# A two-layer hybrid trunk step whose stages start on unnormalised activations

## The chip, the cores and the metric

The kernel runs on one core of one Trainium2 chip. The metric is the device time of one execution in microseconds (us). A core has a matrix engine (PE, with its weight loads PEld), a vector engine (DVE), a scalar engine (ACT), a general engine (POOL) and a queue engine (SP) that only issues DMAs. The engines run their own instruction streams in order and meet at semaphores.

## The reference

Two groups of tokens, 128 context tokens and 256 latent tokens, go through two layers with the same weights (width 1024). The kernel holds them as 384 columns. Each layer is a feed-forward block, a token-mixing block and a second feed-forward block. Each of the three begins with a normalisation, a modulation that depends on the group, and a product:

```
def rmsnorm(x, g):
    y = xf * lax.rsqrt(jnp.mean(xf * xf, axis=-1, keepdims=True) + EPS)
    return y * g

h = rmsnorm(x, norm) * (1 + sc) + sh
x = x + 0.5 * g1 * ((silu(h @ w1) * (h @ w3)) @ w2)      # feed-forward
proj = h @ w_in                                          # token mixing
```

So what a stage multiplies by its weights is x * r * w + sh, where r is one number per token (the reciprocal root), w = norm * (1 + sc) one number per channel and group, and sh one number per channel and group. Token mixing has neighbourhood, windowed and differential attention and a long convolution (hyena), whose filters a small MLP with sines makes; four gated branches are merged and multiplied by w_out. The time-step modulations (w_ada) are also products of this program.

## The kernel before

**Layout.** Activations lie with the channels on the 128 partitions: `x`, `h_hi` and `h_lo` are eight chunks of 128 channels by 384 tokens (`T`). Every weight tile (128 output channels, up to 1024 input channels) is fetched by SP into a ring of four slots (`raw`), split by ACT into a rounded part `hi` (L557) and by DVE into the remainder `lo` (L781, called "a split" below), and PE makes three matmuls per chunk: hi by h_hi, hi by h_lo, lo by h_hi (`tile`, L1278 to L1289). A tile of eight chunks is 24 matmuls of 384 columns. Results go to four PSUM banks in turn. Before a tile PE waits for its split (`lo_ready`) and for the bank's last result to be drained (`drained`).

**Stages.** `PHASES` lists them: norm, feed-forward (`up` and `down` in thirds of 8, 8 and 6 blocks), norm, mix (22 `proj` tiles, 32 `fused` gate tiles, 8 `out` tiles), norm, feed-forward; twice, then a last norm. There are seven norms, numbered k = 0 to 6. k = 1 and 4 stand ahead of a mix, k = 2, 3 and 5 ahead of a feed-forward.

**A norm** (L573, L822, L1169, L1302, L1313). While the last eight tiles of the stage ahead are added into x (`add_to_x`, two instructions per chunk, L916), ACT squares each finished chunk (L571) and POOL adds the squares up (L1175). PE then sums over the partitions (L1309), ACT takes the root (L584), DVE the reciprocal (L827) and a diagonal matrix (L829), PE spreads the result over all partitions with two matmuls (L1315, L1316), and then chunk by chunk DVE multiplies x by it (`scaled`, L856), ACT applies weight and shift (L595), DVE rounds (`h_hi`, L866), POOL takes the remainder (`h_lo`, L1189). PE starts the next stage's tiles when the first chunk's `h_lo` is there (`first_blocks`, L1331: the first four tiles of a feed-forward go chunk by chunk, the last two lagging; in a mix tiles 0 and 1 go in quarters by turns).

**Order on the engines.** Each engine's order is written out. In `down` (L919) DVE does for each of 8 tiles: one split for the tile three ahead, `add_to_x`, then the modulation products that `ADA_SHARE` puts there (two instructions of 1024 columns, L907). The last third of `down` has 3 of them at k = 1 and at k = 4, and 2 at k = 3. In `up` (L876) DVE does a split per tile, and for each pair of tiles two products of the silu with the second tile's bank (`gf`, L892, and `g_hi`, L894); the second of them frees both banks. POOL then takes `g_lo` (L1166). In the mix, `mix_plan` lays the side work between quarters of tiles (`paced`): the filter MLP (`sinmlp` 0 and 1: one small PE product, seven DVE operations L1001 to L1007, one sine on ACT L663, each), then `taps`, `tapsum`, `scale` and `filter` over the tiles up to `FILTER_TILES` = 12, then neighbourhood attention. `mix` on every engine walks that plan in order.

## Time and profile before

| What | us |
|---|---|
| Median of 3 runs (lowest, highest) | 2133.49 (2133.03, 2134.76) |
| The profiled execution: its own time | 2135.39 |
| Its span in the trace | 2133.6 |
| PE busy | 2026.4 |
| DVE busy | 1446.9 |
| ACT busy | 730.6 |
| POOL busy | 515.0 |

The span is the time from the first to the last instruction in the trace; the profiled execution's own time has 1.8 us around it. A matmul's duration in the trace overlaps the next one's, so PE's busy time is read as "when PE had work", and its rate from the distance of one start to the next.

### The profile page before, as it was taken

To read this page: it belongs to the slowest core of one execution; us is meant where nothing else is said; L and a number is where in the kernel's file an instruction comes from. 1 tells how busy PE (TensorE), PEld (TensorE's weight loads), DVE (VectorE), ACT (ScalarE), POOL (GpSimd) and SP (SyncE) were. 2 spreads that over 40 slices of the span, in tenths; PEclk is the share of its full clock that TensorE was granted. 3 is DMA by queue.
4 is the path that set the end of the run, shared out by engine and by line. 5 is a ranking of instruction groups with operands and counts; after the bars stand their busy time and mean duration, and the time that the engine had idled before them with its cause. 6 is when DMAs were issued, how large, how long until landed. Compare 5 with 4: busy or idle time off the path is not lost.

```text
span 2133.6 us, 29756 instructions
## 1 busy us (share of the span) xinstructions
PE 2026.4 (95%) x11052; PEld 1895.2 (89%) x11052; DVE 1446.9 (68%) x2274; ACT 730.6 (34%) x1127; POOL 515.0 (24%) x376
## 2 busy tenths in 40 slices
PE   6999998998899999999999999899899999999998
PEld 6999997877668989999989999888676799899998
DVE  7889897556574458888878778865657544584444
ACT  3322234233343244222342222433333423432222
POOL 2402023111124523120241111320122353320112
PEclk9999998999999999999999999899999999999999
DMA  7776663222122335656556556422211223454332
GB/s 305 255 229 227 224 213 117 83 89 70 54 73 76 102 128 177 206 188 209 195 199 201 193 185 210 149 97 92 79 62 62 75 81 108 138 179 137 128 126 81
DMA packets 82537, 309.53 MB, mean 145 GB/s; under 512 B 9428, under 2 KB 10890, under 8 KB 81536
## 3 DMA queue, kind: packets, MB, share of 16 engines
q1 hardware_dynamic: 80064, 299.36, 42.0%
q0 software_dynamic: 2368, 8.80, 1.2%
q8 instruction: 62, 1.02, 0.2%
q14 instruction: 43, 0.35, 0.1%
HBM read 305.24 MB, written 2.88 MB: 144 GB/s over the span
## 4 chain that ended last, share of the span: by engine, by line
PE 78%; DVE 14%; ACT 4%; issue 2%; DMA 0%; POOL 0%; SPq 0%; DVEq 0%; ACTq 0%; POOLq 0%
PE bank L1287 67%; DVE lo L781 3%; PE ps_br L1287 2%; PE ps_s L1496 2%; PE ps_o L1522 2%; DVE tiny L1062 1%; ACT hi L557 1%; ACT pr L709 1%; DVE areaG L1114 1%; DVE areaM L907 1%; DVE tiny L1077 1%; DVE x L916 1%; ACT areaM L595 1%; DVE areaO L839 1%; ACT prT L717 1%
## 5 line engine op out<-in xcount | busy, mean ns | idle before, releaser
L1287 PE MATMUL bank<-h_hi,hi 128*128 128x384 f32 x2400 | 842.2, 351 | 23.6 <-POOL h_lo L1189 19.2
L1287 PE MATMUL bank<-h_hi,lo 128*128 128x384 f32 x2400 | 812.2, 338 | 0.0
L1287 PE MATMUL bank<-h_lo,hi 128*128 128x384 f32 x2400 | 812.0, 338 | 0.0
L781 DVE TENSOR_TENSOR lo<-raw,hi 128x1024 fp32r<-128x1024 f32 (+1 forms) x396 | 489.4, 1238 | 208.8 <-ACT hi L557 207.3
L557 ACT ACTIVATE hi<-raw 128x1024 fp32r<-128x1024 f32 (+1 forms) x396 | 431.7, 1092 | 523.5 <-PE bank L1287 520.1
L1287 PEld LDWEIGHTS bank<-h_hi,hi 128*128 128x128 f32 x2400 | 457.6, 191 | 79.2 <-issue 51.5
L1287 PEld LDWEIGHTS bank<-h_lo,hi 128*128 128x128 f32 x2400 | 457.9, 191 | 1.4
L1287 PEld LDWEIGHTS bank<-h_hi,lo 128*128 128x128 f32 x2400 | 457.1, 190 | 0.0
L1166 POOL TENSOR_TENSOR g_lo<-areaF,g_hi 128x384 f32 x88 | 161.7, 1838 | 784.6 <-DVE g_hi L894 784.6
L1287 PE MATMUL bank<-g_hi,hi 128*128 128x384 f32 x704 | 237.0, 337 | 2.6 <-POOL g_lo L1166 2.6
L1287 PE MATMUL bank<-g_lo,hi 128*128 128x384 f32 x704 | 236.6, 336 | 0.0
L1287 PE MATMUL bank<-g_hi,lo 128*128 128x384 f32 x704 | 236.6, 336 | 0.0
L907 DVE SCALAR_TENSOR_TENSOR areaM<-areaM,areaO 128x1024 f32<-128x1024 f32 x128 | 206.9, 1616 | 0.0
L1197 POOL TENSOR_TENSOR lo<-raw,hi 128x640 fp32r<-128x640 f32 x64 | 124.1, 1939 | 251.5 <-ACT hi L557 251.5
L907 DVE SCALAR_TENSOR_TENSOR areaO<-areaM,areaO 128x1024 f32<-128x1024 f32 x128 | 169.8, 1326 | 0.0
L916 DVE SCALAR_TENSOR_TENSOR x<-bank,coef,x 128x128 f32<-128x128 f32 x224 | 82.9, 411 | 92.1 <-PE bank L1287 92.0
L614 ACT ACTIVATE areaF<-bank 128x384 f32<-128x384 f32 x88 | 43.3, 492 | 284.8 <-PE bank L1287 284.8
L1287 PEld LDWEIGHTS bank<-g_hi,hi 128*128 128x128 f32 x704 | 132.3, 188 | 3.9 <-POOL g_lo L1166 3.9
L1287 PEld LDWEIGHTS bank<-g_hi,lo 128*128 128x128 f32 x704 | 132.3, 188 | 0.0
L1287 PEld LDWEIGHTS bank<-g_lo,hi 128*128 128x128 f32 x704 | 132.3, 188 | 0.0
L709 ACT ACTIVATE pr<-ps_s,tiny 128x384 f32<-128x384 f32 (+1 forms) x96 | 48.5, 505 | 166.3 <-DVE tiny L1062 166.1
L892 DVE TENSOR_TENSOR areaF<-areaF,bank 128x384 f32<-128x384 f32 x88 | 48.5, 551 | 79.2 <-PE bank L1287 68.7
(209 smaller groups left out, 1754.0 us busy)
## 6 DMA issues: line engine op xcount, KB each, us to landing
raw<-w_main SPq DMA_DIRECT2D x332, 512.0 KB, 4.2
areaM<-w_ada SPq DMA_DIRECT2D x134, 512.0 KB, 3.7
raw<-w_fused SPq DMA_DIRECT2D x64, 640.0 KB, 3.8
areaG<-w_ada SPq DMA_DIRECT2D x7, 512.0 KB, 11.8
areaO<-c_rep SPq DMA_DIRECT2D x3, 1024.0 KB, 5.6
areaE<-bias POOLq DMA_DIRECT2D x2, 1024.0 KB, 7.3
x<-x_in SPq DMA_DIRECT2D x1, 1536.0 KB, 8.4
areaE<-w_ada SPq DMA_DIRECT2D x3, 512.0 KB, 15.4
```

What stands on the lines that cost most here:

```text
L557: act.activation(hi[:, slot, 0:width(base)], raw[:, slot, 0:width(base)], ACT.Copy).then_inc(hi_ready, 1)
L614: act.activation(sil[:, s, :], bank[(n0 + j) % RING][:, 0:T], ACT.Silu).then_inc(silu_done, 1)
L709: act.activation(dst, ps_s[:, 0:nk_], ACT.Exp, bias=nm, accum_out=tiny[:, 12 + r % 4:13 + r % 4]).then_inc(exp_done, 1)
L781: dve.tensor_tensor(lo[:, slot, 0:w], raw[:, slot, 0:w], hi[:, slot, 0:w].bitcast(F32), ALU.subtract).then_inc(lo_ready, 1)
L892: dve.tensor_tensor(gf[:, j // 2 % 2, :], sil[:, j // 2 % 2, :], b, ALU.mult).then_inc(gf_ready, 1)
L907: last = dve.scalar_tensor_tensor(out, ada_raw[slot], 1.0, cond_rows[:, g, :], ALU.mult, ALU.mult, accum_out=mod[:, a, g:g + 1])
L916: last = dve.scalar_tensor_tensor(xs, bank[n % RING][:, t0:t1], coef[:, 2, c, g:g + 1], xs, ALU.mult, ALU.add)
L1166: pool.tensor_tensor(g_lo[:, at, :].rearrange("p a t -> p (a t)"), gf[:, s, :], g_hi[:, at, :].rearrange("p a t -> p (a t)").bitcast(F32), ...
L1197: pool.tensor_tensor(lo[:, slot, POOL_FROM:1280], raw[:, slot, POOL_FROM:1280], hi[:, slot, POOL_FROM:1280].bitcast(F32), ALU.subtract).th ...
L1287: last = pe.matmul(dst, wt[:, slot, w], ac[:, c, :], start=c == 0 and k == 0, stop=c == chunks - 1 and k == 2)
L1496: pe.matmul(ps_s[:, 0:k1 - k0], q[a:e, blk, P * b:P * (b + 1)], kt[a:e, kb, k0:k1], start=True, stop=True).then_inc(scores_ready, 1)
L1522: last = pe.matmul(ps_o[64 * hh:64 * hh + 64, P * b:P * (b + 1)], vt[:, ch, col:col + 64], prT[:, P * i:P * (i + 1)], start=i == 0, stop=i ...
```

## The change

The product of r with the operand is taken out of the chain ahead of the matmuls. For the five inner norms (k = 1 to 5) a stage's first tiles run on u = x * w (weight alone), rounded into `h_hi` by ACT and its remainder into `h_lo` by DVE while the stage ahead still finishes; the shift sh, split the same way, stands as two more columns (one per group) behind the 384. The result is then u @ W in 384 columns and sh @ W in two, and the drain makes r * (u @ W) + sh @ W. r comes from a sum that one more POOL addition completes, two ones-matmuls on PE (`square_rows`) after the first tile or the third chunk, a root over 384 columns on ACT and a reciprocal over 384 columns on DVE. In the three feed-forwards behind k = 2, 3 and 5 all `up` tiles stay on u, and every drain has the product with r and the shift in it. In the mixes only the first four `proj` tiles do (`RAW_TILES`); during them the normalised h is made as before, for the other tiles. `w_out`'s operand moves to `g_hi`, `g_lo`; a few areas change places. `raw_high` and the first `raw_norm` below run on ACT, `raw_low`, the reciprocal, `drain`, `raw_after` and the piece of `up` on DVE, `square_rows` and `first_tiles` on PE. `sinmlp` 0 moves behind the first quarter of tile 4. The diff, cut to what the prediction speaks of:

```diff
-FILTER_TILES = 12
+RAW_TILES = 4
+FILTER_TILES = 13
...
-    fil = [1.5, ("sinmlp", 1), 5.5]
+    fil = [1.0, ("sinmlp", 0), 1.5, ("sinmlp", 1), 4.5]
...
-    plan = [("sinmlp", 0)] + [s for pair in zip(parts(proj[0:1]), parts(proj[1:2])) for s in pair]
-    plan += paced(parts(proj[2:FILTER_TILES]), fil)
+    plan = paced(parts(proj[RAW_TILES:FILTER_TILES]), fil)
...
+            def raw_high(p, c):
+                k = nidx(p)
+                act.wait_ge(coef_ready, k)
+                for g, (t0, t1) in enumerate(GROUPS):
+                    last = act.activation(h_hi[:, c, t0:t1], x[:, c, t0:t1], ACT.Identity, scale=coef[:, 0, c, g:g + 1])
+                last.then_inc(raw_hi, 1)
+
+            def raw_norm(p):
+                x_square(C - 1, p.n0)
+                raw_high(p, C - 1)
+                split(p.n0 + AHEAD)
+                act.preload_act_table(ACT.Sqrt)
+                act.wait_ge(ss_ready, nidx(p) + 1)
+                act.activation(rstd_row, ps_o[:, 0:T], ACT.Sqrt, bias=eps, scale=1.0 / D).then_inc(rms_ready, 1)
...
+            def raw_low(p, c):
+                dve.wait_ge(raw_hi, C * (nidx(p) - 1) + c + 1)
+                for g, (t0, t1) in enumerate(GROUPS):
+                    last = dve.scalar_tensor_tensor(h_lo[:, c, t0:t1], x[:, c, t0:t1], coef[:, 0, c, g:g + 1],
+                                                    h_hi[:, c, t0:t1].bitcast(F32), ALU.mult, ALU.subtract)
+                last.then_inc(raw_lo, 1)
...
+                dve.reciprocal(rstd_row, rstd_row).then_inc(row_ready, 1)
...
+                def drain(j):
+                    link(dve.tensor_tensor(raw_row, bank[(p.n0 + j) % RING][:, 0:T + 2], rstd_one, ALU.mult))
+                    for g, (t0, t1) in enumerate(GROUPS):
+                        last = dve.tensor_scalar(dst[:, t0:t1], raw_row[:, t0:t1], raw_row[:, T + g:T + g + 1], s, ALU.add, ALU.mult)
+                    last.then_inc(drained, 1)
+                for c in range(C):
+                    dve.tensor_tensor(sq[:, c, :], x[:, c, :], rstd_row, ALU.mult).then_inc(xn_ready, 1)
+                split(p.n0 + AHEAD + 1)
+                for c in range(4):
+                    cast(c)
+                drain(0)
...
+                    if p.q and j % 2 == 0:
+                        dve.wait_ge(tile_done, n + 1)
+                        dve.tensor_tensor(sil[:, s, :], b[:, 0:T + 2], rstd_one, ALU.mult).then_inc(scaled_ready, 1)
+                    elif p.q:
+                        dve.wait_ge(tile_done, n + 1)
+                        dve.wait_ge(g_lo_ready, f - 1)
+                        link(dve.tensor_tensor(gf[:, s, :], b[:, 0:T + 2], rstd_one, ALU.mult))
+                        dve.wait_ge(silu_done, f + 1)
+                        for g, (t0, t1) in enumerate(GROUPS):
+                            last = dve.scalar_tensor_tensor(gf[:, s, t0:t1], gf[:, s, t0:t1], gf[:, s, T + g:T + g + 1], sil[:, s, t0:t1],
+                                                            ALU.add, ALU.mult)
+                        last.then_inc(gf_ready, 1)
...
+            def raw_after(p, c):
+                if c == 0:
+                    raw_shift(p)
+                else:
+                    raw_low(p, c - 1)
+                if c == C - 1:
+                    raw_low(p, c)
...
+            def square_rows(p):
+                k = nidx(p)
+                pe.wait_ge(sq_sum, sums_before(k) + C - 1)
+                pe.matmul(ps_o[:, 0:256], ones, sq[:, 0, 0:256], start=True, stop=True)
+                pe.matmul(ps_o[:, 256:T], ones, sq[:, 0, 256:T], start=True, stop=True).then_inc(ss_ready, 1)
...
+            def first_tiles(p, norm):
+                def chunk(c):
+                    pe.wait_ge(raw_lo, C * (nidx(norm) - 1) + c + 1)
+                for j in range(4):
+                    ready(p.n0 + j)
+                    tile(p.n0 + j, h_hi, h_lo, C, T + 2, None if j else chunk)
+                    if j == 0:
+                        square_rows(norm)
```

In `up`, ACT now takes the silu from the scaled copy in two instructions (one per group, with the shift as bias) and also makes `g_hi` from `gf`, which frees the two banks.

**DVE, the last `down` tiles ahead of a mix.** Before, from tile 6 to the norm; `x<-bank` is add_to_x, `lo` a split, `modb` and `coef` the scale and shift:

```order
L916 SCALAR_TENSOR_TENSOR x<-bank,coef,x 128x256
L809 TENSOR_TENSOR modb<-mod,vv 128x16
L819 SCALAR_TENSOR_TENSOR coef<-modb,vv 128x16
L809 TENSOR_TENSOR modb<-mod,vv 128x16
L781 TENSOR_TENSOR lo<-raw,hi 128x1024
L916 SCALAR_TENSOR_TENSOR x<-bank,coef,x 128x128
L916 SCALAR_TENSOR_TENSOR x<-bank,coef,x 128x256
L827 RECIPROCAL tiny<-tiny 128x3
```

After, from tile 6 to the norm; `h_lo<-x,coef,h_hi` is raw_low:

```order
L830 TENSOR_TENSOR lo<-raw,hi 128x1024
L1037 SCALAR_TENSOR_TENSOR x<-bank,coef,x 128x128
L1037 SCALAR_TENSOR_TENSOR x<-bank,coef,x 128x256
L882 SCALAR_TENSOR_TENSOR h_lo<-x,coef,h_hi 128x128
L882 SCALAR_TENSOR_TENSOR h_lo<-x,coef,h_hi 128x256
L830 TENSOR_TENSOR lo<-raw,hi 128x1024
L1037 SCALAR_TENSOR_TENSOR x<-bank,coef,x 128x128
L1037 SCALAR_TENSOR_TENSOR x<-bank,coef,x 128x256
L882 SCALAR_TENSOR_TENSOR h_lo<-x,coef,h_hi 128x128
L882 SCALAR_TENSOR_TENSOR h_lo<-x,coef,h_hi 128x256
```

Behind each add_to_x from tile 1 on stands a pair of raw_low for the chunk before; scale and shift moved to tile 0.

**DVE, the end of the norm ahead of the mix, after the change.** `pr<-bank,prT` is the product with r in a raw drain, the two behind it add the shift; `areaG<-ps_s` begins `sinmlp` 0:

```order
L902 CAST h_hi<-areaM 128x384 x2
L909 TENSOR_TENSOR pr<-bank,prT 128x386
L911 TENSOR_SCALAR kt<-pr 128x128
L911 TENSOR_SCALAR kt<-pr 128x256
L830 TENSOR_TENSOR lo<-raw,hi 128x1024
L909 TENSOR_TENSOR pr<-bank,prT 128x386
L911 TENSOR_SCALAR kt<-pr 128x128
L911 TENSOR_SCALAR kt<-pr 128x256
L1138 TENSOR_SCALAR areaG<-ps_s,vv 64x384
L1140 TENSOR_SCALAR areaG<-areaG 64x384
```

The seven operations of `sinmlp` 0 stood right behind the last cast before; now four raw drains and two more splits stand among the casts ahead of them.

**PE, proj tile 4 in the mix, after the change.** L1582 and L1585 are the small products of `sinmlp` 0 and 1:

```order
L1582 MATMUL ps_s<-areaG 64x384
L1424 MATMUL bank<-h_hi,hi 128x384
L1424 MATMUL bank<-h_lo,hi 128x384
L1424 MATMUL bank<-h_hi,lo 128x384
L1424 MATMUL bank<-h_hi,hi 128x384
L1424 MATMUL bank<-h_lo,hi 128x384
L1424 MATMUL bank<-h_hi,lo 128x384
L1585 MATMUL ps_s<-areaF,areaG 64x384
```

Six matmuls stand between the two now; 60 stood there before. Behind the second stand 24 matmuls ahead of the first `taps`, where 30 stood.

## Rows read from the trace of the kernel before

**Rows 1.** The page: busy time of PE and DVE, and the chain by engine.

```profile
PE 2026.4 (95%) x11052; PEld 1895.2 (89%) x11052; DVE 1446.9 (68%) x2274; ACT 730.6 (34%) x1127; POOL 515.0 (24%) x376
...
PE 78%; DVE 14%; ACT 4%; issue 2%; DMA 0%; POOL 0%; SPq 0%; DVEq 0%; ACTq 0%; POOLq 0%
```

**Rows 2.** The chain in order of time (start, length, what), norm k = 2.

```profile
752.85 4.16 PE bank L1287 x24
...
794.10 0.75 DVE x L916 x2
...
794.88 0.53 ACT areaF L571
...
799.75 0.99 ACT areaM L595 x2
...
802.26 27.91 PE bank L1287 x144
```

**Rows 3.** Windows, norm k = 2: stretch, length, busy PE, PEld, DVE, ACT, POOL; PE clock.

```profile
804.00:806.00 2.00, 2.00 (x8) 2.00 (x8) 1.72 (x4) 1.79 (x5) 1.70 (x2) 0.50 0.00 0
```

**Rows 4.** The same chain view at norm k = 3 (last down and first up tiles).

```profile
1056.21 1.80 POOL g_lo L1166
1058.06 22.65 PE bank L1287 x129
...
1088.80 252.58 PE bank L1287 x1440
```

**Rows 5.** DVE in order of time at norm k = 3 (brackets: idle time before).

```profile
1080.73 0.74 DVE L916 SCALAR_TENSOR_TENSOR x<-bank,coef,x 128x128 f32<-128x128 f32 x2 [0.55 <-PE bank L1287]
```

**Rows 6.** DVE in order of time, last down ahead of k = 1.

```profile
304.49 1.22 DVE L781 TENSOR_TENSOR lo<-raw,hi 128x1024 fp32r<-128x1024 f32 x1
...
312.14 1.39 DVE L907 SCALAR_TENSOR_TENSOR areaO<-areaM,areaO 128x1024 f32<-128x1024 f32 x1
...
313.46 2.03 DVE L907 SCALAR_TENSOR_TENSOR areaM<-areaM,areaO 128x1024 f32<-128x1024 f32 x1
...
328.55 0.73 DVE L916 SCALAR_TENSOR_TENSOR x<-bank,coef,x 128x128 f32<-128x128 f32 x2
```

**Rows 7.** PE in order of time at norm k = 1: last down and first proj matmul.

```profile
325.82 0.34 PE L1287 MATMUL bank<-g_hi,lo 128*128 128x384 f32 x1
...
337.41 0.66 PE L1287 MATMUL bank<-h_hi,hi 128*128 128x384 f32 x1 [1.40 <-POOL h_lo L1189]
```

**Rows 8.** Groups by line and shape: count, then busy us, mean ns, idle before.

```profile
L1175 POOL TENSOR_TENSOR areaF<-areaF 128x384 f32<-128x384 f32 x42 | 62.4, 1486 | 117.9 <-ACT areaF L571 117.2
L866 DVE CAST h_hi<-areaM 128x384 fp32r<-128x384 f32 x48 | 35.5, 740 | 6.8 <-ACT areaM L595 6.4
L856 DVE TENSOR_TENSOR areaF<-x,ps_o 128x384 f32<-128x384 f32 x48 | 25.6, 545 | 8.5 <-PE ps_o L1316 8.4
L1027 DVE RECIPROCAL pr<-pr 128x512 f32<-128x512 f32 x4 | 13.4, 3353 | 0.1
L972 DVE TENSOR_SCALAR areaG<-bank 128x384 f32<-128x384 f32 x30 | 16.3, 550 | 11.3 <-PE bank L1287 11.0
```

**Rows 9.** The chain view in the first mix: MLP, taps and filters.

```profile
355.17 0.59 DVE areaG L1001
...
358.69 0.53 ACT areaF L663
...
359.27 1.12 PE ps_s L1431 x2
360.39 4.89 PE bank L1287 x18
...
383.89 1.73 PE ps_s L1457 x8
```

**Rows 10.** Windows in up stages: columns as in rows 3.

```profile
72.00:80.40 8.40, 8.40 (x50) 8.40 (x49) 8.40 (x8) 2.82 (x4) 8.33 (x3) 1.00 0.57 208
...
1010.80:1019.10 8.30, 8.30 (x50) 8.30 (x49) 7.14 (x11) 2.50 (x3) 1.93 (x1) 1.00 0.81 250
```

More of the change, by code:

```diff
@@ L440, in build @@
         BR_OF = {NA: 0, SWA: 1, DF: 3}
-        tiles = {}
+        tiles = {("proj", k): k for k in range(RAW_TILES)}
         for step in plan:
@@ L873, in h_low @@
                 dve.wait_ge(h_hi_ready, count + 1)
-                dve.tensor_tensor(h_lo[:, c, :], src, h_hi[:, c, :].bitcast(F32), ALU.subtract).then_inc(h_lo_ready, 1)
+                dve.tensor_tensor(g_lo[:, c, :], src, g_hi[:, c, :].bitcast(F32), ALU.subtract).then_inc(h_lo_ready, 1)
             def up(p):
-                if p.first and p.ffn == 1:
-                    dve.wait_ge(kv_out, 16 * 6 * (p.l + 1))
                 for j in range(p.tiles):
@@ L921, in down @@
                     residual_gate(p.l, (G1, G3)[p.ffn])
+                raw = norm_of(p) if p.third == 2 and is_raw(norm_of(p)) else None
                 for j in range(C):
@@ L924, in down @@
                     add_to_x(p.n0 + j, j)
+                    if raw is not None:
+                        raw_after(raw, j)
                     modulations(p.n0 + j)
-                    if p.third == 2 and j == C - 2:
-                        following = PHASES[[q is p for q in PHASES].index(True) + 1]
-                        if following.which < 3:
-                            scale_and_shift(following)
             def proj_place(k):
@@ L1276, in ready, with tile @@
                     pe.wait_ge(drained, base - RING + 1 + 4 * rep)
-            def tile(base, a_hi, a_lo, chunks, cols, before=None, off=0, out=None, count=True, only=None):
+            def tile(base, a_hi, a_lo, chunks, cols, before=None, off=0, out=None, count=True, only=None, used=None):
                 slot = base % RING
@@ L1286, in tile @@
                     for k, (wt, ac) in enumerate(((hi, a_hi), (hi, a_lo), (lo, a_hi))):
-                        last = pe.matmul(dst, wt[:, slot, w], ac[:, c, :], start=c == 0 and k == 0, stop=c == chunks - 1 and k == 2)
+                        last = pe.matmul(dst, wt[:, slot, w], ac[:, c, 0:cols], start=c == 0 and k == 0, stop=c == chunks - 1 and k == 2)
                 if count and c == chunks - 1:
                     last.then_inc(tile_done, 1)
+                elif used is not None:
+                    last.then_inc(used, 1)
             def part_of(step):
@@ L1344, in first_blocks @@
                                 ready(n + j)
-                            tile(n + j, h_hi, h_lo, C, T, only=(c - lag,))
+                            tile(n + j, h_hi, h_lo, C, T if norm is None else T + 2, only=(c - lag,),
+                                 used=raw_used if norm is not None and j == RAW_TILES - 1 else None)
+                    if norm is not None and c == 2:
+                        square_rows(norm)
+            def first_tiles(p, norm):
+                def chunk(c):
+                    pe.wait_ge(raw_lo, C * (nidx(norm) - 1) + c + 1)
+                for j in range(4):
+                    ready(p.n0 + j)
+                    tile(p.n0 + j, h_hi, h_lo, C, T + 2, None if j else chunk)
+                    if j == 0:
+                        square_rows(norm)
             def up(p):
@@ L1354, in up @@
                         ready(n0 + j, i)
-                        tile(n0 + j, h_hi, h_lo, C, T)
+                        tile(n0 + j, h_hi, h_lo, C, T + 2 if p.q else T)
             def down(p):
@@ L1387, in mix @@
                         before = None
-                        if step[1] == 0:
-                            hp = 4 * l + (1 if kind == "proj" else 2)
+                        if step[:2] in (("proj", RAW_TILES), ("out", 0)):
+                            hp = 2 * l + (1 if kind == "proj" else 2)
                             def before(c, hp=hp):
                                 pe.wait_ge(h_lo_ready, C * hp + c + 1)
-                        tile(p.n0 + tile_of(step), h_hi, h_lo, C, T, before, only=part_of(step))
+                        a_hi, a_lo = (h_hi, h_lo) if kind == "proj" else (g_hi, g_lo)
+                        tile(p.n0 + tile_of(step), a_hi, a_lo, C, T, before, only=part_of(step))
                     elif kind == "fused":
@@ L1589, in nidx, with is_raw, full, sums_before @@
     return [id(q) for q in NORM_PHASES].index(id(p))
-def hp8(p):
-    if p.kind == "norm":
-        return C * p.hp
-    return C * (4 * p.l + (0 if p.ffn == 0 else 3))
+def is_raw(p):
+    return p.kind == "norm" and p.which < 3 and nidx(p) > 0
+def full(p):
+    return p.l + 1 if p.which == 1 else 0
+def sums_before(k):
+    return (C - 2) * min(k, 1) + (C - 1) * max(k - 1, 0)
+def norm_of(p):
+    return PHASES[[q is p for q in PHASES].index(True) + 1]
+def norm_before(p):
+    return PHASES[[q is p for q in PHASES].index(True) - 1]
 def shape_constants():
```

185 lines of the change are left out of this document (129 added, 56 removed).

## The prediction

> **What bounds the kernel now.** I read the page first. PE has work 95% of the span and DVE 68%, and the chain that ended last lies on PE for 78% and on DVE for 14% [rows 1]. So the matmul stream is the bound, and a gain can only come from stretches in which PE has nothing to do or runs at half clock. The chain in order of time shows these at the norms. At k = 2 the last matmul before the norm ends at 794.1, the next stage's first starts at 802.26, and the chain between them goes through DVE, ACT, PE and POOL in turn [rows 2]. That is 8.2 us. At full clock 24 matmuls take 4.16 us, 0.173 each [rows 2], so the 144 behind the gap would take 24.96; they took 27.91, or 2.95 more. The windows say why: behind the gap the granted clock is 0.50, which is 1.2 GHz of 2.4 [rows 3]. A norm ahead of a feed-forward so costs 11.1 us. At k = 3 it is the same (1058.06 + 22.65 = 1080.7 to 1088.80, then 252.58 for 1440 matmuls against 249.6: 8.1 + 3.0) [rows 4], and k = 5 repeats k = 2. Ahead of a mix PE waits longer, 326.0 to 337.41 [rows 7], but there it is DVE that is late: from 304.49 to 329.2 it has no idle time [rows 6], k = 4 repeating k = 1.
>
> **The change, part by part.**
>
> *Feed-forward starts.* With u needing no root, seven of the eight chunks' `h_hi` can stand before the last tile ends, and six chunks' `h_lo`. PE takes 3 matmuls per chunk, 0.52 us, so it reaches chunk 6 after 3.1 us and chunk 7 after 3.6. Chunk 7 needs add_to_x 0.75, the square 0.53, raw_high (nearest row: ACT's pair of instructions on one chunk, 0.99) [rows 2], and raw_low. No row shows raw_low; the nearest is add_to_x, the same operation in the same two sizes, 0.73 [rows 6]. That one reads PSUM, raw_low two SBUF areas. While POOL worked, the modulation product from `areaM`, also with two SBUF inputs, took 2.03, and the one ahead of it, which met less of POOL's work, 1.39 [rows 6]. I take 0.7, and 0.5 to 1.15 as bounds. The sum is 3.0 us, so k = 2 and k = 5 have no stall. What PE gets in addition is `square_rows`: 384 full-precision columns. Four products of 256 columns took 1.73 [rows 9], so 0.65 us, at most 1.3 at half clock. Without a gap there is no half clock. Gain at k = 2 and k = 5: 11.1 - 0.65 = 10.4 each. The root (0.5) and the reciprocal (3.35 x 384/512 = 2.5 [rows 8]) come while tiles 1 to 3 run and are due 17 us after the start: hidden, as are the two new instructions of ACT per chunk.
>
> At k = 3 DVE is the late one. It idles 0.55 us before its last add_to_x [rows 5]; six raw_low pairs (4.2) and two small operations (0.4) now stand ahead of that, so it comes 4.0 us later, ends at 1085.5, raw_low of chunk 6 at 1086.2 and of chunk 7 at 1087.8. PE, which starts at 1080.7, ends tile 0 at 1088.4 instead of 1084.9: 3.5 us of stall. Gain 6.9. The three together: **27.7 us**.
>
> *Mix starts.* PE still ends the last down tile at 326.0, but DVE's last add_to_x, which ended at 329.3 [rows 6], is 4.6 later, at 333.9. Square 0.5, POOL's last addition 1.49 [rows 8], `square_rows` 0.65, the root 0.5, with handovers: the reciprocal can start at 337.3 and ends at 339.8. DVE then has eight products (0.5 each: 4.0), three splits (1.2 each: 3.6), eight casts (0.74: 5.9) and four drains [rows 6, 8]. A drain is the product with r from PSUM, 0.55, and two slices, about 0.35 each for lack of a nearer row: 1.25, four are 5.0. That ends at 358.3, and waits for PE's last use of a chunk before it may be overwritten add one or two: 359.5. Only then does `sinmlp` 0 start. In the trace a chain took 3.5, its sine 0.53 [rows 9]. So its sine is out at 363.6, `sinmlp` 1's product at 364.4, and its sine at 368.5. PE's order has only six matmuls between the two products: it has done the raw tiles (about 350), waits for the first drain, does 2 us of tile 4 and then stands for about 9 us until 363.6. Behind that 24 matmuls at first at half clock take 4.2 + 2.95 = 7.1. So `taps` starts on PE at about 371.5, where it was 359.27 [rows 9]. Against these 12.2 us stand 22 quarter tiles done by then instead of 15, 7 x 1.04 = 7.3, and the half clock behind 359.27 that does not come again (18 matmuls in 4.89 [rows 9] instead of 3.12: 1.8). Loss 3.1; the same filters over 36 quarters instead of 40 and attention over 36 instead of 40 leave a little less cover, 0.4. **Each mix start loses 3.5 us, two 7.0.** Bounds: with uncovered casts and raw_low at 0.5 it gains 4.5, with every DVE operation slowed by POOL it loses 8 more.
>
> On those slowed operations the Trainium skill speaks (GPSIMD Engine Reference, Specifications): GpSimd shares its SBUF interfaces with VectorE and contends with VectorE instructions that have two SBUF inputs. The row of 2.03 agrees; the rule would put raw_low at its upper bound wherever POOL adds squares.
>
> *The up stages.* 44 tiles in three feed-forwards and 4 in two mixes, 3360 matmuls, have two columns more. No row shows 386 columns; in proportion it is 2 x 0.173/384 = 0.9 ns each, **3.0 us**; nothing at the least, and at the price of a full-precision column (1.73/4/256 = 1.7 ns) 11 us. For a pair of tiles DVE did two operations of 0.55; now two of 0.55 and a pair like add_to_x's, 0.7 more. Windows of 8.3 us show DVE at 7.14 in the up stage of layer 0's second feed-forward, and at 8.40 of 8.40 in its first with PE at 8.40 as well [rows 10]: PE does not notice a full DVE there, since splits run three tiles ahead and banks are freed a tile early. I cost it at nothing; if the cover goes, a pair is 0.7 longer (below). At the ends of up, POOL's last `g_lo` starts a step later (an ACT copy of 0.5 more): POOL ended at 1058.01 and PE started at 1058.06 [rows 4], so here it shows, 0.6 at three short thirds, and 0.15 at six long ones with more cover: **2.7 us**. `w_out`'s operand: the chain to its first chunk is the same, nothing.
>
> *Sum*: 27.7 - 7.0 - 3.0 - 2.7 = 15.0 us. The profiled execution had 2135.4, 1.9 above the median, so 2120.4 on its scale and 2118.5 on the median's.
>
> **The rivals.** (a) *The mix starts gain too.* If DVE's queue is shorter than I summed (its bounds above), and PE's raw tiles replace the 11.4 us gap, each mix gains 4.5 or more instead of losing 3.5: 2118.5 - 16 = 2102.5. For it: PE truly has 16.7 us of raw tiles to do in that gap. Against it: six matmuls between two products with 4 us of DVE chain between them.
>
> (b) *POOL slows DVE at every start.* raw_low at 1.15, casts at 0.93, splits at 2.0: 8 us at each mix and 2.7 more at k = 3, 2118.5 + 19 = 2137, no change or just slower. For it the 2.03 row; against it, POOL is busy only 24% of the span [rows 1], and the splits and casts already have their means from such stretches.
>
> (c) *DVE becomes the bound of the up stages*, which ends on the other side: the drain of a pair is now four steps (scale, silu, product, ACT copy) where one DVE product ended it, and DVE stands for two tiles per pair. There are 66 pairs; a fully uncovered 0.7 each is 46 us, 2165; half of it 2142. It decides from 0.3 us per pair on, where it eats the 15 and 4 more. For it: windows with DVE at 7.14 plus 0.7 of 8.3, in-order waits. Against it: the first feed-forward's rows with DVE full and PE full.
>
> (d) *It does not do what it says*: PE stands at `square_rows` because POOL's last sum is late, and little of the gap goes. In a feed-forward it comes after 4.2 us of tile 0, the sum after about 3; 2 us each would be 2124.
>
> **How the numbers follow.** Two tenths of a per cent, 4.3 us, is about what a measurement of this kernel tells from no change. The forecast with (d) as its edge, 2108 to 2128, has 0.54; (a) 0.16; (b) 0.15; (c) 0.15. Faster by over 0.2% is the forecast but for its upper edge, and (a): 0.68. (b) splits into 0.11 of no change and 0.04 of slower; with a little from the forecast's edge, same is 0.13; slower, with (c), 0.19. The range takes in (a) to its middle and (c) at less than half: 2100 to 2140.
>
> **What would show it.** At k = 2 and 5 the matmuls of the next stage follow within 1 us and the clock stays at 1.0; at k = 3 a wait for `h_lo` of about 3 us in tile 0. In the mixes a single PE wait of some 9 us for `sinmlp`'s sine, right behind the first quarters of tile 4, and windows at 0.50 behind it. In up stages no PE wait for a bank. I am wrong if that sine wait is under 4 us (a), if raw_low's mean is above 1 us for its pair (b), or if PE waits for ACT's `g_hi` in up (c).

## The result and the profile after

The changed kernel took 2154.7 us (median of 4 runs, 2152.92 to 2159.72), the kernel before beside it 2134.12 (2133.03 to 2135.89): ratio 1.0096, with a 95% interval of 1.008 to 1.0111. It is slower by 20 us. 2118.5 was forecast, with a range of 2100 to 2140. The profiled execution has a span of 2151.1 us, 17.5 more than before.

The page, busy time and chain by engine:

```profile
PE 2029.4 (94%) x10992; PEld 1898.5 (88%) x10992; DVE 1492.9 (69%) x2460; ACT 785.2 (37%) x1291; POOL 448.2 (21%) x357
...
PE 62%; DVE 25%; ACT 6%; issue 6%; DMA 0%; POOL 0%; ACTq 0%; SPq 0%; DVEq 0%; POOLq 0%
```

In [rows 1] PE had 78% of the chain and DVE 14%. PE's busy time is nearly the same; what grew is the part of the chain in which PE's next work hangs on DVE and ACT. The gaps of 8 us at the norms ahead of a feed-forward are gone; at k = 3 waits of 2.3 us are left. Windows at k = 2 (stretch, length, busy PE, PEld, DVE, ACT, POOL; clock), where [rows 3] had 0.50:

```profile
799.00:801.00 2.00, 2.00 (x13) 2.00 (x12) 1.35 (x4) 0.58 (x2) 0.00 (x0) 1.00 0.81 258
...
804.00:806.00 2.00, 2.00 (x14) 1.97 (x13) 0.84 (x1) 1.44 (x2) 0.00 (x0) 1.00 0.59 135
```

So the time is lost elsewhere. Reading PE's first and last matmul of each stretch in both traces and subtracting gives, in us: first feed-forward +1.6, first mix +4.3, second feed-forward +3.4, third +7.7, second mix +2.6, fourth -1.1, the head and the last norm -1.0: together 17.5. In the three feed-forwards that run on u (+10.0), the starts gave 27.9, the matmuls on h took 12 more, and the places where up gives way to down (waits and half clock) took 25.9 more.

**The matmuls on h.** PE in order of time, first matmul of an up third and first of the down behind it, before:

```profile
904.90 0.34 PE L1287 MATMUL bank<-h_hi,hi 128*128 128x384 f32 x1
...
971.49 0.33 PE L1287 MATMUL bank<-g_hi,hi 128*128 128x384 f32 x1
```

and after, once with 384 columns (first feed-forward, not on u) and once with 386:

```profile
150.34 0.34 PE L1424 MATMUL bank<-h_hi,hi 128*128 128x384 f32 x1
...
217.65 0.34 PE L1424 MATMUL bank<-g_hi,hi 128*128 128x384 f32 x1
...
907.11 0.34 PE L1424 MATMUL bank<-h_hi,hi 128*128 128x386 f32 x1
...
975.14 0.34 PE L1424 MATMUL bank<-g_hi,hi 128*128 128x384 f32 x1
```

Each stretch is 384 matmuls: 66.59 us before, 173.4 ns each; 67.31 and 68.03 after, 175.3 and 177.2 ns. Even matmuls that kept their 384 columns became dearer. Those on g_hi and g_lo stayed at 173.4.

**The ends of up.** Some of PE's waits, the longest in total among them (total, times, longest):

```profile
PE ps_s L1585 <- ACT areaF L712: 13.3, 2, 6.7
PE bank L1424 <- ACT areaF L645: 12.8, 4, 4.1
...
PE bank L1424 <- POOL g_lo L1303: 7.2, 6, 2.0
PE bank L1424 <- DVE lo L830: 4.7, 5, 1.5
```

The first is `sinmlp`'s sine. The second, ACT's silu, and the third, `g_lo`, stand where down begins. DVE in order of time in the last tiles of the first up third behind k = 2 (brackets: idle time before):

```profile
861.59 0.55 DVE L997 TENSOR_TENSOR areaF<-bank,prT 128x386 f32<-128x386 f32 x1
863.96 1.23 DVE L830 TENSOR_TENSOR lo<-raw,hi 128x1024 fp32r<-128x1024 f32 x1 [1.82 <-ACT hi L563]
865.10 0.55 DVE L1002 TENSOR_TENSOR areaF<-bank,prT 128x386 f32<-128x386 f32 x1
865.69 0.75 DVE L1005 SCALAR_TENSOR_TENSOR areaF<-areaF 128x128 f32<-128x128 f32 x2
866.36 1.22 DVE L1028 SCALAR_TENSOR_TENSOR areaO<-areaM,areaO 128x1024 f32<-128x1024 f32 x1
...
867.50 2.03 DVE L1028 SCALAR_TENSOR_TENSOR areaM<-areaM,areaO 128x1024 f32<-128x1024 f32 x1
...
869.46 1.22 DVE L830 TENSOR_TENSOR lo<-raw,hi 128x1024 fp32r<-128x1024 f32 x1
870.60 0.55 DVE L997 TENSOR_TENSOR areaF<-bank,prT 128x386 f32<-128x386 f32 x1
```

and ACT there:

```profile
862.17 0.81 ACT L645 ACTIVATE areaF<-areaF 128x128 f32<-128x128 f32 x2 [2.98 <-DVE areaF L997]
862.88 1.04 ACT L563 ACTIVATE hi<-raw 128x1024 fp32r<-128x1024 f32 x1
```

The two engines wait for each other. DVE scales the first tile of a pair (L997), ACT waits for that with its silu (L645) and has its split of the second tile (L563) behind the silu; DVE's split waits for ACT's, 1.82 us of nothing in each pair. From one L997 to the next it is 9.01 us, of which DVE works 7.2; PE's 48 matmuls take 8.51. DVE falls back some 0.5 us per pair (the distances in this third run from 8.10 to 9.77, 8.98 in the mean), which PE, three splits ahead, doesn't notice until the third ends. Eight pairs of 0.5 are 4 us, near the wait that is found here, with the half clock (0.50, 1.2 GHz) behind it. The sum is no rule: the second third behind k = 3 has 9.06 us in the mean and a wait of 1.49. PE's row at the end of the third shown, then the windows:

```profile
872.41 0.66 PE L1424 MATMUL bank<-g_hi,hi 128*128 128x384 f32 x1 [4.10 <-ACT areaF L645]
```

```profile
870.00:872.00 2.00, 0.00 (x0) 0.00 (x0) 1.14 (x2) 0.82 (x3) 0.00 (x0) 0.96 0.68 209
872.00:874.00 2.00, 1.59 (x5) 1.62 (x6) 1.04 (x1) 0.93 (x1) 0.00 (x0) 0.50 0.81 262
```

Behind k = 5 only the first third has modulation products (3 us of a pair), and only its end is late, by 5.3 us; the other two lose nothing. DVE in a pair of the second third there:

```profile
1966.12 0.56 DVE L997 TENSOR_TENSOR areaF<-bank,prT 128x386 f32<-128x386 f32 x1 [1.85 <-PE bank L1424]
1968.50 1.23 DVE L830 TENSOR_TENSOR lo<-raw,hi 128x1024 fp32r<-128x1024 f32 x1 [1.82 <-ACT hi L563]
...
1974.62 0.56 DVE L997 TENSOR_TENSOR areaF<-bank,prT 128x386 f32<-128x386 f32 x1
```

The wait of 1.82 us for ACT is there as well, but the pair takes 8.50 us, PE's pace. So the wait costs nothing by itself; it costs where modulation products fill the rest of the pair.

### The profile page after: what moved, and what is told of

It reads as the page before. It is cut to its first block, busy times and chain, and to the rows that moved or that the text cites. A ratio compares the mean times of both kernels' runs of the same rounds, so it can differ in the third digit from the quotient of the medians.

```text
span 2151.1 us, 30049 instructions
## 1 busy us (share of the span) xinstructions
PE 2029.4 (94%) x10992; PEld 1898.5 (88%) x10992; DVE 1492.9 (69%) x2460; ACT 785.2 (37%) x1291; POOL 448.2 (21%) x357
## 4 chain that ended last, share of the span: by engine, by line
PE 62%; DVE 25%; ACT 6%; issue 6%; DMA 0%; POOL 0%; ACTq 0%; SPq 0%; DVEq 0%; POOLq 0%
PE bank L1424 51%; DVE lo L830 5%; DVE areaM L1028 4%; DVE areaO L1028 3%; ACT hi L563 3%; PE ps_br L1424 2%; PE ps_s L1664 2%; PE ps_o L1690 2%; DVE tiny L1199 1%; DVE areaF L1005 1%; DVE areaF L1002 1%; ACT pr L758 1%; DVE areaF L997 1%; DVE areaG L1251 1%; DVE x L1037 1%
## 5 line engine op out<-in xcount | busy, mean ns | idle before, releaser
L1424 PE MATMUL bank<-h_hi,hi 128*128 128x384 f32 (+1 forms) x2272 | 801.4, 353 | 17.5 <-POOL h_lo L1326 6.9
L1424 PE MATMUL bank<-h_hi,lo 128*128 128x384 f32 (+1 forms) x2272 | 773.2, 340 | 0.0
L1424 PE MATMUL bank<-h_lo,hi 128*128 128x384 f32 (+1 forms) x2272 | 772.8, 340 | 0.0
L563 ACT ACTIVATE hi<-raw 128x1024 fp32r<-128x1024 f32 (+1 forms) x396 | 430.3, 1087 | 308.9 <-PE bank L1424 306.3
L1424 PEld LDWEIGHTS bank<-h_hi,hi 128*128 128x128 f32 x2272 | 431.0, 190 | 71.7 <-issue 48.9
L1424 PE MATMUL bank<-g_hi,hi 128*128 128x384 f32 x832 | 283.8, 341 | 24.3 <-ACT areaF L645 12.8
L1303 POOL TENSOR_TENSOR g_lo<-areaF,g_hi 128x384 f32 x88 | 107.0, 1217 | 894.3 <-ACT g_hi L654 703.3
L1424 PE MATMUL bank<-g_hi,lo 128*128 128x384 f32 x832 | 282.6, 340 | 0.0
L1424 PE MATMUL bank<-g_lo,hi 128*128 128x384 f32 x832 | 282.3, 339 | 0.0
L1424 PEld LDWEIGHTS bank<-g_hi,hi 128*128 128x128 f32 x832 | 159.9, 192 | 28.6 <-issue 18.0
L645 ACT ACTIVATE areaF<-areaF 128x128 f32<-128x128 f32 (+1 forms) x132 | 53.1, 449 | 171.4 <-DVE areaF L997 171.4
L654 ACT ACTIVATE g_hi<-areaF 128x384 f32 (+1 forms) x66 | 34.7, 526 | 197.9 <-DVE areaF L1005 197.9
```

What stands on the lines that cost most here:

```text
L563: act.activation(hi[:, slot, 0:width(base)], raw[:, slot, 0:width(base)], ACT.Copy).then_inc(hi_ready, 1)
L645: last = act.activation(sil[:, s, t0:t1], sil[:, s, t0:t1], ACT.Silu, bias=sil[:, s, T + g:T + g + 1])
L654: act.activation(dst, gf[:, s, 0:T], ACT.Copy).then_inc(drained, 2)
L1303: pool.tensor_tensor(g_lo[:, at, :].rearrange("p a t -> p (a t)"), gf[:, s, 0:T], g_hi[:, at, :].rearrange("p a t -> p (a t)").bitcast(F32 ...
L1424: last = pe.matmul(dst, wt[:, slot, w], ac[:, c, 0:cols], start=c == 0 and k == 0, stop=c == chunks - 1 and k == 2)
```

## Experiments

Theory A: the price of a matmul on h, by place and columns, is the first loss. Theory B: the loop of DVE and ACT is the second. Theory C: in the mixes the sine's wait is a matter of order. Each ratio is to the kernel before, run beside the experiment, and differences in us between two runs are taken from the ratios.

### Theory B: one split ahead of the silu

```diff
-                    if n0 + j != p.n0 or not p.first:
+                    if (n0 + j != p.n0 or not p.first) and not (p.q and j % 2):
                         split(n0 + j + AHEAD, i)
+                    if p.q and j % 2 == 0:
+                        split(n0 + j + 1 + AHEAD, i)
```

> The changed kernel with one edit on ACT: in the up stages on u, the split of the second tile of a pair stands ahead of the silu instead of behind it. In the trace of the change DVE stands 1.8 us in each pair for that split while ACT's split stands behind the silu, which stands behind DVE's product: a pair takes DVE and ACT 9.0 us, PE 8.5. Theory B (this loop makes DVE late, and the lateness is paid in one wait where up gives way to down, 25.8 us in nine such places with the half clock behind them): the waits of 1 to 4 us there go down to 0.5 to 1 us, about 20 us less, 2134. Rival (DVE's work is too much whatever the order, with 3 us of modulation products in a pair): the same waits, 2155. Rival (the waits are the drain chain of the last pair alone, and a fixed cost at each end): the long ones stay at 3 to 4 us, within 3 us of 2155.

Measured 2136.3 us, ratio 1.0002 (0.9988 to 1.0016): 20 us less than the change. DVE at the same place:

```profile
863.42 0.55 DVE L999 TENSOR_TENSOR areaF<-bank,prT 128x386 f32<-128x386 f32 x1
863.89 1.21 DVE L832 TENSOR_TENSOR lo<-raw,hi 128x1024 fp32r<-128x1024 f32 x1
866.24 0.56 DVE L1004 TENSOR_TENSOR areaF<-bank,prT 128x386 f32<-128x386 f32 x1 [1.14 <-PE bank L1426]
...
871.76 0.55 DVE L999 TENSOR_TENSOR areaF<-bank,prT 128x386 f32<-128x386 f32 x1
```

The split follows at once, DVE waits for PE's bank instead, and the pair takes 8.34 us. The first matmul of the down has no wait:

```profile
874.55 0.34 PE L1426 MATMUL bank<-g_hi,hi 128*128 128x384 f32 x1
```

All nine downs behind an up on u are back to 33.44 us from the first matmul to the last one's end (26.1 in the short ones), as before. The work of DVE is the same, so its amount alone was not the cause. Nor was the order alone: the thirds without modulation products lose nothing in the old order. It took both, 7.2 us of work and a wait of 1.82 that lay between its pieces, to pass PE's 8.51. Two things grew. The first up third behind k = 3, read the same way, went from 71.7 to 75.2 us; that PE now comes there without the delays that had given DVE time is tested below (a_mods). And the first mix took 4.5 us more in this trace, with a granted clock of 0.50 from 605 to 614 us that the change's trace doesn't have; the second mix is as long as in the change.

### Theory A: place and columns of the moving operand

The kernel before, with the distance between chunks changed (the areas behind them, the weights' among them, thereby lie 128 bytes further on):

```diff
-        h_hi, h_lo = sb("h_hi", [P, C, T], F32R), sb("h_lo", [P, C, T], F32R)
+        h_hi, h_lo = sb("h_hi", [P, C, T + 2], F32R), sb("h_lo", [P, C, T + 2], F32R)
```

> The kernel before, with nothing changed but the distance between the chunks of h_hi and h_lo: 386 columns (1544 bytes) instead of 384 (1536). All matmuls keep 384 columns. In the trace of the change a 384-column matmul on h took 175.3 ns from start to start, on g_hi and g_lo, whose chunks lie 384 apart, 173.3. Theory A (the place of a chunk sets it: what does not start on a multiple of 64 bytes costs more): all 7200 matmuls on h go to about 175.3 ns, 7200 x 1.9 = 13.7 us, 2148. Rival (the distance is free, and the 1.9 ns come from something else in the change, more traffic of DVE and ACT for instance): 173.3 ns stay, 2134.

2143.68 us, ratio 1.0035 (1.0024 to 1.0045). An up third between the same two rows:

```profile
905.66 0.34 PE L1287 MATMUL bank<-h_hi,hi 128*128 128x384 f32 x1
...
972.96 0.34 PE L1287 MATMUL bank<-g_hi,hi 128*128 128x384 f32 x1
```

67.30 us, 175.3 ns per matmul, as theory A has it; the change's additional traffic of DVE and ACT isn't the cause. In time 7.5 us came of 13.7. The 4224 matmuls on h of the feed-forwards are 8 us of the sum; the mixes, where PE also waits for side work, show little of their part: from the end of the last down ahead of a mix to the end of the first up third behind it is 1.2 us less than before the first time, 1.1 more the second.

Then two other distances in the changed kernel, `T + 16` for h_hi alone and `T + 8` for both:

> The changed kernel with the chunks of h_hi 400 columns apart (1600 bytes, a multiple of 64), those of h_lo still 386; two of three matmuls on h read h_hi. Theory A: matmuls on h_hi of 384 columns go back to 173.3 ns, those of 386 to about 174.2 (two columns in proportion), those on h_lo stay at 175.3 and 177.2. Two thirds of 3456 at 1.9 ns and of 3360 at 3.0 ns are 11 us: 2144. Rival (386 columns cost 4 ns wherever they lie, only the 384-column ones care for the place): 4.4 us, 2150. Rival (the place is nothing): 2155.

> The changed kernel with the chunks of h_hi and h_lo 392 columns apart (1568 bytes: every chunk starts on a multiple of 32, every second one on a multiple of 64). Theory A with 64 bytes as the unit: the even chunks at 173.3 and 174.2 ns, the odd ones above; about half of 17 us comes back, 2146. With 32 bytes as the unit all of it, 2138. Rival (columns, not places): 6.6 us from the 384-column ones at most, 2148; nothing, 2155.

2162.57 (ratio 1.0125, 1.0109 to 1.0142) and 2158.65 (1.0114, 1.0089 to 1.0138): no better. Matmuls of 384 columns took 175.3 ns in both, those of 386 177.2 and 176.7. The guess of 64 or 32 bytes was wrong. So the price was taken by itself:

```diff
+            for ms in trials():
+                pe.matmul(mark[:, 0:64], hi[:, 0, 0:P], mov[:, 0:64], start=True, stop=True)
+                for wt, n, w, m, cols, start, stop in ms:
+                    last = pe.matmul(bank[n][:, 0:cols], (hi, lo)[wt][:, n, w:w + P], mov[:, m:m + cols], start=start, stop=stop)
```

> Not the reference's computation: no stage of it is computed, and the outputs hold stand-ins. Rival (columns alone, or traffic of other engines): 386 apart gives 173.3 ns with nothing else running, and 386 columns 174.2 or 177 whatever their place.

A marker of 64 columns stands ahead of each row of 96 matmuls. The markers of three rows and of what follows each (chunks 384 apart, 386 apart; 512 apart with 386 columns; weights shifted by 64 bytes, by 128):

```profile
69.84 0.19 PE L393 MATMUL mark<-mov,hi 128*128 128x64 f32 x1
86.59 0.19 PE L393 MATMUL mark<-mov,hi 128*128 128x64 f32 x1
103.53 0.19 PE L393 MATMUL mark<-mov,hi 128*128 128x64 f32 x1
...
256.23 0.19 PE L393 MATMUL mark<-mov,hi 128*128 128x64 f32 x1
273.29 0.19 PE L393 MATMUL mark<-mov,hi 128*128 128x64 f32 x1
...
359.67 0.19 PE L393 MATMUL mark<-mov,hi 128*128 128x64 f32 x1
376.42 0.19 PE L393 MATMUL mark<-mov,hi 128*128 128x64 f32 x1
393.43 0.19 PE L393 MATMUL mark<-mov,hi 128*128 128x64 f32 x1
```

16.75 us, 16.94; 17.06; 16.75, 17.01. With 0.11 us for the marker (16.75 less 96 times 173.3 ns) all rows give, in ns per matmul:

| What differs | ns |
|---|---|
| Chunks 384, 448 or 512 columns apart, 384 columns | 173.3 to 173.4 |
| 386, 392, 400, 416 apart, 384 columns | 175.3, 175.2, 175.9, 175.6 |
| 386, 400, 416, 448 apart, 386 columns | 176.3, 177.1, 176.7, 176.6 |
| All weights or all chunks 8 or 64 bytes later | 173.2 to 173.5 |
| All weights or all chunks 128 bytes later | 176.0 |
| 512 apart; 386, 388, 392, 400, 416 columns | 176.6, 176.7, 177.3, 180.0, 186.8 |
| One chunk; 380, 382 columns | 171.1, 173.4 |

Theory A holds, in another form than guessed: for 384 columns, distances of 384, 448 and 512 columns (multiples of 256 bytes) are free, the four others cost 1.9 to 2.6 ns, a shift of 128 bytes against the weights 2.7. Columns have a price of their own: 512 apart, 386 cost 3.3 ns more than 384; 380 cost 2.2 less. The two prices don't simply add: with 386 columns, chunks 386 apart are no dearer (176.3) than chunks 512 apart (176.6).

Does the shift act so in the kernel, beside all other work? The kernel before with one unused area:

```diff
+        gap = sb("gap", [P, 32])
         raw = sb("raw", [P, RING, 1280])
```

> The kernel before with one unused area of 32 columns (128 bytes) between h_lo and the weights' areas; chunks stay 384 apart, all matmuls keep 384 columns, g_hi and g_lo move with the weights. In micro_moving a shift of 128 bytes between weights and moving columns made a matmul 176.0 ns instead of 173.3, a shift of 8, 32, 64, 256 or 512 bytes did not. If that holds beside the other engines' traffic, the 7200 matmuls on h take 176.0 ns (2.7 us per 1000), those on g stay at 173.3: 7200 x 2.7 = 19 us less what waits swallow, 2147 to 2155. Rival (in the kernel it is the distance between chunks that costs): 2135.

2149.84 us, ratio 1.0075 (1.0056 to 1.0095). Here is an up third and the down behind it:

```profile
150.90 0.34 PE L1288 MATMUL bank<-h_hi,hi 128*128 128x384 f32 x1
...
218.49 0.34 PE L1288 MATMUL bank<-g_hi,hi 128*128 128x384 f32 x1
...
251.78 0.34 PE L1288 MATMUL bank<-h_hi,hi 128*128 128x384 f32 x1
```

67.59 us are 176.0 ns on h; 33.29 us for 192 are 173.4 on g, which moved with the weights. 16 us came of 19.

How much of the change's time is this? Two kernels built on a_mods (below, 0.9964) leave the shift's columns out; the small areas for the shift lie ahead of g_hi in the first, behind g_lo in the second:

```diff
-        h_hi, h_lo = sb("h_hi", [P, C, T + 2], F32R), sb("h_lo", [P, C, T + 2], F32R)
+        h_hi, h_lo = sb("h_hi", [P, C, T], F32R), sb("h_lo", [P, C, T], F32R)
...
-                    tile(p.n0 + j, h_hi, h_lo, C, T + 2, None if j else chunk)
+                    tile(p.n0 + j, h_hi, h_lo, C, T, None if j else chunk)
```

> The kernel of a_mods without the two shift columns: h_hi and h_lo 384 apart as before the change, all matmuls of 384 columns. It leaves out the product of the shift with the weights in every result on u (a zero stands in its place, which the drains still add). Theory A in its last form (the place of h costs 1.9 ns on 3456 matmuls, the place and two columns together 4.0 ns on 3360): 6.6 + 13.4 = 20 us less than a_mods, 2108, with 173.3 ns on h everywhere. Rival (with PE quicker DVE and ACT set the pace of the up stages, or the waits at their ends come back): less than 10 us.

2120.72, ratio 0.9922 (0.9898 to 0.9947), 9 us less than a_mods instead of 20. Its rows tell why; a down:

```profile
216.38 0.34 PE L1429 MATMUL bank<-g_hi,hi 128*128 128x384 f32 x1
...
250.17 0.34 PE L1429 MATMUL bank<-h_hi,hi 128*128 128x384 f32 x1
```

33.79 us for 192 are 176.0 ns: the areas, 128 bytes together, had pushed g off its place.

> As a_noshift (the shift's product left out), with the small areas for the shift behind g_hi and g_lo instead of ahead of them. In a_noshift they moved g_hi and g_lo by 128 bytes against the weights, and the 2496 matmuls on g took 176.0 ns instead of 173.3, 6.7 us that hid part of what h gave back; it came to 9 us less than a_mods instead of 20. Theory A: 173.3 ns on g and on h, 6 to 7 us less than a_noshift, 2113 to 2115. Rival (the trace's price on g is not what took the time): as a_noshift, 2120.

2113.64, ratio 0.9899 (0.9882 to 0.9916): 14 us less than a_mods, with 173.4 ns on h and on g. That is the price of place and columns in time, of 19 by the rows; a wait of 1.1 us stands in the third feed-forward, and that the mixes swallow the rest is not shown. The intervals of the two kernels without the shift overlap; that g pays for its place is shown by the rows, not by their times.

> The kernel of best_a with 48 unused columns (192 bytes) behind h_hi and again behind h_lo, so that the chunks of both start 0 to 56 bytes behind a multiple of 256 and the weights lie on a multiple of 256 from them. In micro_moving all chunks together 8 or 64 bytes off cost nothing; in the changed kernel h_lo starts 64 to 120 bytes off and the weights 128. If those starts are what costs the 384-column matmuls 1.9 ns: 173.3 to 174 ns there, some 6 us less than best_a, 2113. Rival (chunks that lie at changing offsets from one another cost it, as 386 and 392 apart did in micro_moving with the weights in place): as best_a, 2119.

(best_a with `gap1`, `gap2` of 48 columns behind h_hi and h_lo.) 2122.94, ratio 0.9943 (0.9927 to 0.996), best_a had 0.9937. 384 columns on h cost 175.8 ns: the rival, changing offsets from chunk to chunk, is left, though which of them costs what stays open. On the matmuls of 386 columns the starts did count: an up third on u takes 67.72 us instead of 68.04, 176.4 ns each instead of 177.2, the price that 386 columns 386 apart have alone in micro_moving (176.3). No layout with chunks 386 apart was found that is free, and 448 apart was not tried in the kernel, for lack of room.

### The starts, undone and mended

```diff
-(0, 1): (8, 5, 9, 5, 8, 2), (1, 0): (8, 4, 8, 4, 8, 3)
+(0, 1): (8, 5, 9, 5, 8, 0), (1, 0): (9, 4, 9, 4, 8, 3)
```

> The kernel of a_order with the two pairs of modulation products of the last down ahead of norm k = 3 moved to the next layer's first feed-forward, one into its first up third and one into its second. In a_order PE waits there 3 us for raw_low and runs at half clock behind it: the first up third takes 75.2 us instead of 68.9. The prediction had 3.5 us of stall and no half clock. If DVE's lateness of 6 us there is the cause: no wait, about 69 us, 6 us less than a_order, 2130, if the products cost nothing at their new places. Rival (they cost there what they cost here): as a_order.

(a_order with other shares.) 2128.0, ratio 0.9964 (0.9953 to 0.9975), 8 us less than a_order. The first up third behind k = 3 takes 68.9 us like the others: there DVE's modulation products were the cause. In the traces the first mix is shorter as well, by 4.9 us; the half clock that a_order had at 605 us doesn't come.

```diff
+                square_rows(norm)
+                pe.wait_ge(row_ready, nidx(norm))
                 for j in range(4):
                     ready(p.n0 + j)
                     tile(p.n0 + j, h_hi, h_lo, C, T + 2, None if j else chunk)
-                    if j == 0:
-                        square_rows(norm)
```

> The kernel of a_mods with the early start of the three feed-forwards on u taken back alone: PE does square_rows first and waits for the reciprocal before its first tile. The prediction gave the starts 27.7 us (10.4 + 6.9 + 10.4). If they are worth that, with k = 3 now like the others: add_to_x 0.75, a square 0.5, POOL's sum 1.5, the sums 0.65, the root 0.6 and the reciprocal 2.55 with handovers are a gap of 7 to 8 us with 3 us of half clock behind it, 30 us in all, 2158. Rival (the gap would be filled or paid elsewhere anyway): under 20 us.

2155.63, ratio 1.0091 (1.0066 to 1.0116): 27 us more than a_mods. PE at k = 2, and its windows:

```profile
806.41 0.69 PE L1426 MATMUL bank<-h_hi,hi 128*128 128x386 f32 x1 [3.39 <-DVE prT L893]
```

```profile
806.40:808.40 2.00, 1.99 (x6) 2.00 (x7) 0.00 (x0) 0.00 (x0) 0.00 (x0) 0.50 1.03 420
```

The gap is 7.5 us at each of the three, the half clock back behind it.

### Theory C: the sine in the mixes

> The kernel of a_order with sinmlp 1 moved back: 48 matmuls instead of 6 stand on PE between the two small products, 42 more, 7.4 us, taken from what covers the filters behind them. In a_order PE waits 8.8 and 7.7 us there for the sine. Theory C (that wait is a matter of order alone: DVE comes late to sinmlp 0 and PE has too little between the two): the waits go to under 2 us, the half clock behind them too; with a little cover lost 8 to 14 us less than a_order, 2122 to 2128. Rival (the filter chain as a whole is late and the cover is only lent from it): the wait turns up again at taps, sums or filters, within 4 us of a_order.

(a_order with `fil = [1.0, ("sinmlp", 0), 11.0, ("sinmlp", 1), 4.5]`.) 2130.48, ratio 0.9971 (0.996 to 0.9982), 6.6 us less than a_order and under what was expected. The wait for the first sine is gone, but PE waits 2.6 and 4.1 us ahead of taps for the second.

> The kernel of a_mods with sinmlp 1 moved back as in a_sine (42 matmuls between the two small products) and 36 instead of 18 matmuls between it and the first taps. In a_sine the wait for the first sine was gone, and one of 2.6 and 4.1 us stood in front of taps instead. If the order is all that is wrong there: 6 to 8 us less per mix than in a_mods, 2114 to 2119, 15 to 22 below the kernel before. Rival (the filter chain behind lacks the cover): 2124 to 2130.

> As best_a with 36 matmuls between the two small products and 48 ahead of taps: a wait of 1 to 2.5 us for the first sine, none at taps. Within 3 us of best_a.

(a_mods with 11.0 and 9.0 in the same list, and with 9.0 and 12.0.) 2119.55, ratio 0.9937 (0.9916 to 0.9958), and 2120.73, ratio 0.9929 (0.9905 to 0.9953): 5.8 and 7.5 us less than a_mods, where 12 to 16 were expected. In best_a the waits in a mix are smaller and in two places (first mix):

```profile
364.81 0.86 PE L1587 MATMUL ps_s<-areaF,areaG 64*64 64x384 f32 x2 [1.45 <-ACT areaF L714]
...
379.93 1.65 PE L1610 MATMUL ps_t<-areaG,kk 128*128 128x256 f32 x3 [2.87 <-ACT areaG L732]
```

With the like rows of the second mix they are 8.6 us together, where a_mods waits 16.1 for the first sine. So order is half of it. The other half fits the rival, a filter chain that is itself late behind DVE's queue; no run took that part away. The two are equal within their intervals, and both are faster than the kernel before by 0.6 to 0.7% and than the change by 1.6%.

## Why the prediction was wrong, and where it was right

On the trace's scale 15.0 us of gain were forecast and 17.5 of loss came, a miss of 32.5. 23.2 of it are the ends of up (2.7 forecast, 25.9 found), and 10.6 the matmuls on h in the four feed-forwards (3.0 forecast, 13.6 found); the starts and the mixes are off by 0.3 us together, and the head and the last norm took 1.0 less.

**The feed-forward starts: right.** 27.7 us forecast, 27.9 in the trace, 27 by a_late: 10.3 at k = 2 and k = 5 (forecast 10.4), 7.3 at k = 3 (6.9). `raw_low` was priced 0.7 a pair. DVE at the end of the last down ahead of k = 3:

```profile
1091.16 0.73 DVE L882 SCALAR_TENSOR_TENSOR h_lo<-x,coef,h_hi 128x128 fp32r<-128x128 f32 x2
...
1094.97 0.91 DVE L882 SCALAR_TENSOR_TENSOR h_lo<-x,coef,h_hi 128x128 fp32r<-128x128 f32 x2 [0.54 <-ACT h_hi L584]
```

Its line of falsification, 1 us, isn't reached (0.78 in the mean of all pairs), so rival (b) is out. The stall at k = 3 had DVE as its cause, as forecast; but its size was as small as forecast only because PE was late as well. With PE on time (a_order) it was 6.4 us, with a half clock that the prediction had not put behind it.

**The mixes: the mechanism right, the sum by accident.** Forecast were a 9 us wait for the sine and `taps` at 371.5. PE:

```profile
364.53 1.54 PE L1585 MATMUL ps_s<-areaF,areaG 64*64 64x384 f32 x2 [6.71 <-ACT areaF L712]
...
372.26 1.12 PE L1598 MATMUL ps_s<-areaF 64*128 64x512 f32 x2
```

6.7 us, and 372.26. The two mixes lost 6.9 us, 7.0 forecast. But up to 5.3 of it is the matmuls' price (2400 at 1.9 ns and 192 at 3.8), which was not in that term, so the starts alone lost less than forecast, and that the sum came out is luck. Nor can one trace settle a few us of a mix: best_b's two mixes, the same plan twice, took 473.0 and 466.8 us, with a granted clock of 0.50 from 601 to 610 us in the first alone. How much the mixes' own waits swallow of the matmuls' price stays open.

**386 columns: a term mis-sized, and a third of it not seen.** "0.9 ns each, 3.0 us" was 3.8 ns on 3360 matmuls, 12.8 us by the rows. Its upper bound, the price of full-precision columns, 11 us, was the nearer end: micro_moving has 3.3 ns. What no bound held is that the other 3456 matmuls on h, whose columns didn't change, pay 1.9 ns for lying 386 apart. Together 19 to 20 us by the rows, 14 in time.

On this the Trainium skill (TensorE: Matmul & The Clock Gate, Wait — 56ns, not 53.3ns?) says that warm matmuls start N / 2.4 GHz plus about 2.5 ns after one another. By that, as an estimate from the Trainium skill's figure, two columns would be 0.8 ns, 2.8 us in all, near to what I had from proportion; here, with nothing else running, 384 columns take 173.3 ns where it gives 162.5, and 386 take 176.3 to 177.1. They differ, and the measurement decides.

**The up stages: the step that failed.** "PE does not notice a full DVE there … I cost it at nothing" and the 2.7 us for the ends of up: it was 25.9 in the trace, all of it gone from a_order's rows, which is 20 us in time; the start at k = 3 took 3.4 of it. The windows of [rows 10] with DVE and PE both full came from the first feed-forward, where ACT takes the silu straight from the bank. The change made the first tile's drain go DVE, ACT, DVE, with splits standing behind both in-order waits; I summed DVE's work per pair (0.7 more) and not the path through two queues. Rival (c), with 0.15, had the stage and the sign, and half of its 46 us is near the 25.9; that its 2142 lies nearer the measured time than the forecast is in part luck, since the matmuls' price is in neither. Its mechanism, DVE as the bound, was not it: DVE works 7.2 us of PE's 8.51 and stands idle for 1.82, and a_order took the loss away with the same work. The in-order waits that it named were one part of the cause, the modulation products in the pair the other. Rival (d) is out in the feed-forwards (no wait at `square_rows`) and 1.5 us in each mix.

## What to carry to other kernels

When a drain gains a step on another engine, follow one pair of tiles through all in-order queues and time that loop against PE's pace: here a loop 0.5 us too long hid behind the buffers and was paid at the end of the stage. Look at the pairs that carry side work: the same wait was free in those without it. An operand that grows by two columns changes the place of everything behind it: price the moving columns from a row of that very shape, or measure it alone. A gain at a start is real only with the engine that prepares it on time; look for what it does in the last tiles ahead.
